# Even filling of a recurrence on TensorE, and reordered seams around a merge stage

**Profile.** One profiled execution on the slowest core, in us unless ns is written; L12 is line 12 of the kernel. 1 busy time (PEld: TensorE's weight loads), 2 busy tenths in 40 slices (PEclk: granted clock), 3 DMA queues, 4 the chain that ended last, 5 costly groups with the idle time before them and its releaser, 6 DMA issues.

```text
span 1774.7 us, 21572 instructions
## 1 busy us (share of the span) xinstructions
PE 1659.4 (94%) x8097; PEld 1377.6 (78%) x8097; DVE 1074.9 (61%) x1202; ACT 785.2 (44%) x954; POOL 277.6 (16%) x259
## 2 busy tenths in 40 slices
PE   8999999999999999999999989819999999999994
PEld 2787888888887888888878868708888888888883
DVE  3546454655423353254363555468898889889887
ACT  4634233334222511211121133327777877777783
POOL 1020202020000100012121210061222123122203
PEclk9999999999999999999999999859999999999997
DMA  8220000110112111143434433378999999999998
GB/s 342 89 72 24 19 24 25 31 30 25 36 42 84 48 48 42 54 137 107 137 96 148 138 107 127 123 272 309 394 391 395 399 386 400 397 397 388 396 378 299
DMA packets 149110, 326.34 MB, mean 184 GB/s; under 512 B 9104, under 2 KB 71216, under 8 KB 148016
## 3 DMA queue, kind: packets, MB, share of 16 engines
q1 hardware_dynamic: 144144, 307.55, 46.9%
q0 software_dynamic: 4896, 17.83, 3.8%
HBM read 300.18 MB, written 25.17 MB: 183 GB/s over the span
## 4 chain that ended last, share of the span: by engine, by line
PE 89%; DVE 6%; ACT 2%; DMA 1%; issue 1%; POOL 0%; SPq 0%; POOLq 0%; DVEq 0%; ACTq 0%
PE bank L1088 10%; PE bank L1090 10%; PE bank L1089 10%; PE bank L1008 7%; PE bank L1009 7%; PE bank L1010 7%; PE bank L831 5%; PE bank L832 5%; PE bank L833 5%; PE bank L742 3%; PE bank L886 2%; PE bank L758 2%; PE bank L1031 2%; PE bank L857 1%; PE bank L1033 1%; PE bank L1032 1%
## 5 line engine op out<-in xcount | busy, mean ns | idle before, releaser
L1891 DVE TENSOR_TENSOR w_lo<-r_w,w_hi 128x2048 fp32r<-128x2048 f32 x186 | 424.3, 2289 | 57.0 <-ACT w_hi L1423 56.9
L1423 ACT CAST w_hi<-r_w 128x2048 fp32r<-128x2048 f32 x186 | 356.7, 1918 | 83.0 <-PE bank L1090 83.0
L1088 PE MATMUL bank<-w_hi,m_x 128*128 128x512 f32 x512 | 206.0, 402 | 1.5 <-ACT m_x L1429 1.5
L1090 PE MATMUL bank<-w_hi,m_x 128*128 128x512 f32 x512 | 200.9, 392 | 0.0
L1089 PE MATMUL bank<-w_lo,m_x 128*128 128x512 f32 x512 | 200.3, 391 | 0.0
L1535 DVE TENSOR_TENSOR wm<-r_v,wm 128x512 fp32r<-128x512 f32 x72 | 59.3, 827 | 190.5 <-ACT wm L1203 190.4
L1203 ACT CAST wm<-r_v 128x512 fp32r<-128x512 f32 x72 | 43.4, 622 | 289.8 <-DMA r_v<-in_w_in 209.0
L1008 PE MATMUL bank<-h_hi,wm 128*128 128x512 f32 x384 | 152.6, 397 | 0.0
L1009 PE MATMUL bank<-h_lo,wm 128*128 128x512 f32 x384 | 149.4, 389 | 0.0
L1010 PE MATMUL bank<-h_hi,wm 128*128 128x512 f32 x384 | 149.4, 389 | 0.0
L831 PE MATMUL bank<-h_hi,wz 128*128 128x512 f32 x352 | 142.8, 406 | 0.0
(11 more groups left out here) (354 smaller groups left out, 3309.9 us busy)
## 6 DMA issues: line engine op xcount, KB each, us to landing
r_w<-in_exp_w SPq DMA_DIRECT2D x192, 1024.0 KB, 7.9
r_v<-in_w_in SPq DMA_DIRECT2D x112, 256.0 KB, 3.0
r_c<-in_ada_w SPq DMA_DIRECT2D x16, 1024.0 KB, 5.4
r_v<-in_w_branch SPq DMA_DIRECT2D x24, 256.0 KB, 6.3
r_w<-in_ada_w SPq DMA_DIRECT2D x4, 1024.0 KB, 7.6
r_a<-in_x SPq DMA_DIRECT2D x8, 512.0 KB, 14.8
moe<-r_w SPq DMA_DIRECT2D x8, 512.0 KB, 4.0
r_v<-in_x SPq DMA_DIRECT2D x8, 512.0 KB, 5.1
```

What stands on the lines that cost most here:

```text
L1088: nc.tensor.matmul(bank[:], x_hi, whi[to][:, k, cut], start=first, stop=False)
L1090: mm = nc.tensor.matmul(bank[:], x_lo, whi[to][:, k, cut], start=False, stop=last)
L1423: nc.scalar.copy(whi[slot(u)], raw[slot(u)]).then_inc(hi_done, 1)
L1891: nc.vector.tensor_tensor(wlo[slot(u)], raw[slot(u)], whi[slot(u)].bitcast(F32), ALU.subtract).then_inc(lo_done, 1)
```

**Timings so far.**

| what | before |
|---|---|
| median of 3 runs | 1776.17 us (1773.99 to 1777.17) |
| profiled execution, its time | 1776.59 us |
| its span | 1774.7 us |
| mean granted TensorE clock | 0.967 |
| TensorE (PE) busy | 1659.4 us, 94% |
| VectorE (DVE) busy | 1074.9 us, 61% |
| ScalarE (ACT) busy | 785.2 us, 44% |
| GpSimd (POOL) busy | 277.6 us, 16% |
| PE's share of the chain that ended last | 89% |
| recurrence of the four heads | about 130 to 547 us of the span |
| fold on VectorE, between `zb` and `v` | 547.6 to 559.6 us |
| merge stage | about 614 to 1024 us |
| output product `y` | from 1030.2 us |
| a 512-column matmul's step in the chain, at high and low clock | 0.23 and 0.43 us |

**Computes.**

```python
def token_mix(h, s0_f, s0_b, ...):
    z = h @ w_in
    z_a, g_a, z_b, u, v, gates = jnp.split(z, splits, axis=-1)
    q, lf_f, lf_b, vv = hgrn_scan_inputs(z_a, lb_f, lb_b)
    o_a, s_f, s_b = hgrn_bidir(q, lf_f, lf_b, vv, s0_f, s0_b)      # recurrence, both directions
    o_a = rmsnorm(o_a, gnorm_w).reshape(...) * jax.nn.silu(g_a)
    o_b = fourier_mix(z_b)
    o_c = spatial_gate(u, v, sgu_w, sgu_b, sgu_norm_w, n_chunks)
    g = jax.nn.sigmoid(gates).reshape(bsz, t_len, N_BRANCH, D_MODEL)
    merged = g[:, :, 0] * (o_a @ w_branch[0]) + g[:, :, 1] * (o_b @ w_branch[1]) + g[:, :, 2] * (o_c @ w_branch[2])
    return merged @ w_out, s_f, s_b

# layer: x = x + g1 * rmsnorm(token_mix(modulate(rmsnorm(x)))), then
#        x = x + g2 * rmsnorm(expert_choice_moe(modulate(rmsnorm(x)), ...))   # 16 experts
```

**Patch.** The units `z` of the recurrence are cut into quarter pieces `zk` (one 128-row tile of the inner dimension, for all its column jobs), and `GAPS` says how many pieces stand in each of ten gaps of a head. Gaps are put between levels 3 and 4 and between the two halves of `kv`. The gate projection `ga` of head 1 is made in head 1 instead of head 2; the count of pieces is 36, 40, 32 and 40 in heads 0 to 3 (36, 32, 40 and 40 before). `prepare` of the next head stands behind level 4 and not before level 3. The fold is cut in two around the first `v` unit. In the merge stage `o_split` of the next branch comes ahead of the conditioning sum of its merge; the 1 MB conditioning load is requested behind the third weight piece of a merge and not behind the first. At the end the output weights are split from the next to last merge on, and the first token tile of the merged operand gets its own buffer `mt_first`, the sum of that half being done on VectorE instead of GpSimd; the last conditioning row is finished on VectorE behind these splits.

```diff
+GAPS = {32: (4, 4, 3, 3, 2, 3, 3, 3, 3, 4), 36: (4, 4, 4, 4, 4, 3, 3, 4, 2, 4), 40: (4, 4, 4, 4, 4, 4, 4, 4, 3, 5)}
...
     for h in range(H):
-        fill = z_units(h + 1) if h + 1 < H else [("z", "u", g, kh) for g in range(4) for kh in range(2)]
-        gate = [("z", "ga", h - 1, kh) for kh in range(2)] if h > 1 else []
-        steps += [("level", h, 0), ("v_turn", h) if h else ("z", "ga", 0, 1), ("level", h, 1), fill[0]]
-        steps += [("ctx_turn", h), ("level", h, 2), fill[1], ("ctx_state", h)] + gate[:1]
+        names = [("ff", h + 1), ("fb", h + 1), ("q", h + 1), ("i", h + 1)] if h + 1 < H else [("u", g) for g in range(4)]
+        if h in (1, 3):
+            names.insert(1, ("ga", {1: 1, 3: 2}[h]))
+        fill = [p for n in names for p in pieces(*n)]
+        if h == 0:
+            fill = pieces("ga", 0)[4:] + fill
+        counts = GAPS[len(fill)]
+        gap = [fill[sum(counts[:i]):sum(counts[:i + 1])] for i in range(len(counts))]
+        steps += [("level", h, 0)] + ([("v_turn", h)] if h else []) + [("level", h, 1)] + gap[0]
+        steps += [("ctx_turn", h), ("level", h, 2)] + gap[1] + [("ctx_state", h), ("level", h, 3)] + gap[2]
+        steps += [("level", h, 4)] + gap[3] + ([("o_turn", h - 1)] if h else [])
         if h + 1 < H:
             steps += [("prepare", h + 1, 0)]
-        steps += [("level", h, 3)] + gate[1:]
-        steps += [("level", h, 4), fill[2]] + ([("o_turn", h - 1)] if h else [])
-        steps += [("level", h, 5), fill[3], ("level", h, 6), fill[4], ("level", h, 7), fill[5], ("k_turn", h)]
+        steps += [("level", h, 5)] + gap[4] + [("level", h, 6)] + gap[5] + [("level", h, 7)] + gap[6] + [("k_turn", h)]
         if h + 1 < H:
             steps += [("prepare", h + 1, 1)]
-        steps += [fill[6], ("kv", h), fill[7]]
+        steps += gap[7] + [("kv", h, 0)] + gap[8] + [("kv", h, 1)] + gap[9]
...
-    steps += [("o_turn", H - 1)] + [("wide", "zb", k) for k in range(NK)] + [("fold",)]
-    steps += [("wide", "v", k) for k in range(NK)]
+    steps += [("o_turn", H - 1)] + [("wide", "zb", k) for k in range(NK)] + [("fold", 0), ("wide", "v", 0), ("fold", 1)]
+    steps += [("wide", "v", k) for k in range(1, NK)]
...
-        if j == 0 and q:
-            steps += [("o_split", b, g) for g in range(4)]
-        if q == len(MERGE) - 1:
-            steps += [("out_split", 0)]
         steps += [("merge", q)] + ([("vv_norm",)] if q == 0 else [])
+        if j == NK - 1 and q + 1 < len(MERGE):
+            steps += [("o_split", b + 1, g) for g in range(4)]
...
-    steps += [("out_split", 1), ("m_split", 0), ("out_split", 2), ("m_split", 1), ("out_split", 3)]
+        if q == len(MERGE) - 2:
+            steps += [("out_hi", 0), ("out_hi", 1), ("out_lo", 0)]
+    steps += [("m_first",), ("out_lo", 1), ("out_hi", 2), ("out_lo", 2), ("m_split", 1), ("out_hi", 3), ("out_lo", 3), ("ada_norm", 7)]
...
-                if i % 3 or i // 3 - 1 not in ADA_AT:
+                if i % 3 < 2 or i // 3 - 1 not in ADA_AT:
...
+                elif kind == "m_first":
+                    act.wait_ge(m_lo_done, MERGE_UNITS)
+                    for ks, merged in ((slice(0, NK - 1), 4 * NK - 3), (slice(NK - 1, NK), 4 * NK - 1)):
+                        act.wait_ge(merged_done, merged)
+                        nc.scalar.copy(mt_first[:, 0, ks, :], mT[:, ks, 0:P]).then_inc(mt_hi_done, 1)
...
+                        if q == len(MERGE) - 1 and j == 0:
+                            dve.wait_ge(*stream.drained(key))
+                            nc.vector.tensor_tensor(mT[:, jj, 0:HALF], mT[:, jj, 0:HALF], gated[0], ALU.add).then_inc(merged_done, 1)
+                            for part, ks in enumerate((slice(0, NK - 1), slice(NK - 1, NK))):
+                                dve.wait_ge(mt_hi_done, part + 1)
+                                nc.vector.tensor_tensor(mt_first[:, 1, ks, :], mT[:, ks, 0:P], mt_first[:, 0, ks, :].bitcast(F32),
+                                                        ALU.subtract).then_inc(mt_lo_done, 1)
```

More of the change, by code:

```diff
@@ L154, in schedule, with pieces @@
     steps += [("ada_turn",), ("modulate",), ("h_split",)]
-    def z_units(h):
-        return [("z", w, h, kh) for w in ("ff", "fb", "q", "i") for kh in range(2)]
+    def pieces(name, h):
+        return [("zk", name, h, kh, k) for kh in range(2) for k in range(4)]
     steps += [("zm", "i", 0, 0), ("zm", "ff", 0, 0), ("c_norm", 0), ("c_norm", 1), ("zm", "i", 0, 1), ("c_turn",)]
-    steps += [("zm", "ff", 0, 1), ("zc", "i"), ("zc", "ff"), ("z", "fb", 0, 0), ("z", "fb", 0, 1), ("z", "q", 0, 0)]
@@ L161, in schedule @@
-    steps += [("prepare", 0, 0), ("z", "q", 0, 1), ("prepare", 0, 1), ("v_turn", 0), ("z", "ga", 0, 0), ("prepare", 0, 2)]
+    steps += [("zm", "ff", 0, 1), ("zc", "i"), ("zc", "ff")] + pieces("fb", 0) + pieces("q", 0)[:4]
+    steps += [("prepare", 0, 0)] + pieces("q", 0)[4:] + [("prepare", 0, 1), ("v_turn", 0)] + pieces("ga", 0)[:4] + [("prepare", 0, 2)]
     for h in range(H):
-        fill = z_units(h + 1) if h + 1 < H else [("z", "u", g, kh) for g in range(4) for kh in range(2)]
-        gate = [("z", "ga", h - 1, kh) for kh in range(2)] if h > 1 else []
-        steps += [("level", h, 0), ("v_turn", h) if h else ("z", "ga", 0, 1), ("level", h, 1), fill[0]]
-        steps += [("ctx_turn", h), ("level", h, 2), fill[1], ("ctx_state", h)] + gate[:1]
+        names = [("ff", h + 1), ("fb", h + 1), ("q", h + 1), ("i", h + 1)] if h + 1 < H else [("u", g) for g in range(4)]
[9 more added lines that the diff above has]
+        steps += [("level", h, 4)] + gap[3] + ([("o_turn", h - 1)] if h else [])
@@ L177, in schedule @@
         steps += [("out", h)]
-    steps += [("z", "ga", H - 1, kh) for kh in range(2)]
-    steps += [("o_turn", H - 1)] + [("wide", "zb", k) for k in range(NK)] + [("fold",)]
-    steps += [("wide", "v", k) for k in range(NK)]
+    steps += pieces("ga", H - 1)
+    steps += [("o_turn", H - 1)] + [("wide", "zb", k) for k in range(NK)] + [("fold", 0), ("wide", "v", 0), ("fold", 1)]
+    steps += [("wide", "v", k) for k in range(1, NK)]
     for g in range(4):
@@ L208, in build @@
     STEPS = schedule()
-    UNITS_Z = [("z",) + st[1:] if st[0] == "zm" else st for st in STEPS if st[0] in ("z", "zm", "wide")]
+    UNITS_Z = [("z",) + st[1:4] if st[0] in ("zm", "zk") else st for st in STEPS
+               if st[0] in ("zm", "wide") or st[0] == "zk" and st[4] == 0]
     z_index = {st: i for i, st in enumerate(UNITS_Z)}
@@ L301, in build @@
         mt_lo = place("mt_lo", AT_V + 2 * D, 2 * D, F32R)[:].rearrange("p (s k t) -> p s k t", s=2, k=NK)
+        mt_first = place("mt_first", AT_V + 6 * D, 2 * D, F32R)[:].rearrange("p (s k t) -> p s k t", s=2, k=NK)
         ident = sb("ident", [P, P])
@@ L425, in build @@
                 S2.plan(("zj", st[1], 0, 2), "act")
-            elif k == "z":
-                if st[3] == 0:
+            elif k == "zk":
+                if st[3] == 0 and st[4] == 0:
                     for j in range(3 if st[1] in ("i", "ff", "fb") else 2):
@@ L438, in build @@
             elif k == "kv":
-                for j in range(4):
-                    S2.plan(st + (j,), "dve")
+                for j in (2 * st[2], 2 * st[2] + 1):
+                    S2.plan(("kv", st[1], j), "dve")
             elif k == "out":
@@ L817, in _ @@
                     mm.then_inc(S2.full, 1)
[L818 to L824, removed]
+                elif kind == "zk":
+                    _, name, h, kh, k = st
+                    unit = ("z", name, h, kh)
+                    u, kx = pair_of(z_index[unit]), 4 * kh + k
+                    if k == 0:
+                        pe.wait_ge(z_lo_done, z_index[unit] + 1)
+                    w_hi, w_lo = wz_hi[u][:, k, :], wz_lo[u][:, k, :]
+                    for j, key in enumerate(z_jobs(unit)):
+                        bank = G.bank(key) if kx else claim(G, key)
                         xh, xl = (h_hi, h_lo) if j < 2 else (hc_hi, hc_lo)
@@ L827, in _ @@
                         cut = slice(base, base + width)
[L828 to L834, removed]
+                        nc.tensor.matmul(bank[:, 0:width], w_hi, xh[:, kx, cut], start=(kx == 0), stop=False)
+                        nc.tensor.matmul(bank[:, 0:width], w_hi, xl[:, kx, cut], start=False, stop=False)
+                        mm = nc.tensor.matmul(bank[:, 0:width], w_lo, xh[:, kx, cut], start=False, stop=(kx == NK - 1))
+                        if kx == NK - 1:
                             mm.then_inc(G.full, 1)
-                    if not kh:
+                    if kx == 3:
                         mm.then_inc(z_used, 1)
@@ L914, in _ @@
                 elif kind == "kv":
-                    h = st[1]
-                    for j in range(4):
-                        bank = claim(S2, st + (j,))
+                    _, h, half = st
+                    for j in (2 * half, 2 * half + 1):
+                        bank = claim(S2, ("kv", h, j))
                         if j == 0:
```

(62 more changed lines are left out.)

**Outcome.** Change in run time: -2.4%.

The kernel after takes 1733.9 us (median of 4 runs, 1732.9 to 1734.3) against 1776.4 us before: a ratio of 0.9762, 95% interval 0.9745 to 0.9779, 42.5 us less. The profiled execution took 1734.29 us with a span of 1732.4 us, 42.3 us under the span before. Every matmul is still there (8097), with the same work in each.

The account below looks back on a forecast made before the run. The prediction took TensorE to set the pace, losing time only in waits and the clock drops behind them: 1776.2 - 30.3 (waits) - 12 (clock) + 5 (new waits), about 1739, given as 1740 us, between 1732 and 1756.

Parts of the forecast that it names:

- fold: At the fold: the v projection's 2.5 us wait goes, and the v split comes some 7 us sooner.
- output product: At the start of the output product: a TensorE wait of 5.2 us is removed.
- the two waits at levels: In two heads of the recurrence: a level's wait for ScalarE, with no fill ahead, 4.3 us, is removed.
- The waits: From recurrence to output product: the named TensorE waits, together 30.3 us, are all removed.
- the state products' second half: In each recurrence head: its wait for VectorE to empty two banks, 11.1 us in four, is removed.
- branch seam: At the second branch seam in the merges: a TensorE wait of 2.9 us is removed.
- The clock: Behind nine waits: time at the lower clock is regained, 12 us of 16 possible, an estimate.
- New waits: Shorter gaps, and head 2 with 32 pieces instead of 40: new waits and their clock cost 5 us.
- The step that failed: In the merges: branch splits are sent ahead of the conditioning sums, among the changes to remove waits; seam wait 2.9 us.
- The output seam: At the output: the product starts within a microsecond of the last merge; fourth weight piece perhaps late by 1 us or so.

**Why the prediction was right, and where it was not.**

The forecast was 1740 us between 1732 and 1756, faster with a chance of 0.93; the kernel took 1733.9 us.

**Main cause.** TensorE sets the pace from the projections to the output product, and the change removes time in which it stood still, together with the half-speed stretches that followed. The larger part lies in the recurrence: with the quarter pieces, the ten gaps and the divided state products alone, on an otherwise old kernel, the time was 1748.5 us, 26.7 us less than before. In the traces the recurrence is 28.0 us shorter, about 18 us of it idle time (19.7 us of named waits gone, 1.5 us new) and the rest busy time, read as clock. Of these 28.0 us the pieces between the two halves of the state products account for 17.0 us, as a kernel without them shows; the other 11.0 us, the two waits at levels above all, were not isolated. The stretch with the fold gave 4.3 us, the merges 4.8 us, the start of the output product 5.7 us.

**The waits.** The forecast named 30.3 us of waits and took them all as removable. All of them went: the state products' second half (11.1 us in four heads), the two level waits (8.6 us), output product (5.2 us), branch seam (2.9 us), fold (2.5 us). That they had a real price was shown for one kind by putting it back: with the halves of the state products joined again, the wait was 11.1 us again and the kernel took 1753.0 us instead of 1733.9 us.

**The clock.** The forecast counted 12 us, of 16 possible, for the stretches at the lower clock behind the waits; it was 15.2 us, by PE's busy time for the same 8097 matmuls (1659.4 against 1644.2 us). The mechanism was right, the size a little low. With the joined state products the granted clock fell at three of four equal waits of 2.8 us (0.91 over 20 us at each of the three, 1.00 at the fourth); with one quarter-unit left between the halves the waits were 1.0 to 1.4 us, the clock stayed at 1.00 at all four, and the kernel took 1740.1 us. The Trainium skill, page "TensorE: Matmul & The Clock Gate", Part 1, says that the clock has two states and that a hardware monitor picks one by how busy the array has lately been, by a look that runs freely of the program. The traces agree as far as they go: the granted clock is 1.00 or, as over 242 to 246 us of the kernel before, 0.50 (1.2 GHz), averages between them come from windows that hold both, and the same wait of 2.8 us brought it down in one head and not in another. That it is the free-running look which decides was not tested.

**New waits.** The forecast took off 5 us for waits that the evened gaps would bring and their clock, mainly in head 2, which now has 32 pieces instead of 40. They were 2.1 us (0.8 and 0.7 us at the level of head 2 that follows the gap of two pieces, as forecast; 0.6 us at the fourth output weight piece), and none of them brought the clock down. The forecast's sum was 1738.9 us, 5.0 us too high: the clock gave 3.2 us more and the new waits took 2.9 us less, while the idle time that is gone, 27.1 us, is 1.1 us short of the named waits (30.3 less 2.1). The last 1.1 us up to 1740 were rounding.

**The step that failed.** The forecast gave the branch seam's gain to the splits being sent ahead of the conditioning sums, and gave no price at all to the 1 MB load being requested behind a merge's third weight piece. The runs show the reverse. With the splits behind the sum again, the kernel took 1733.2 us, no more than the kernel after; with the load behind the first piece as well, 1739.1 us and the wait was 3.2 us; and with the load alone put back, splits still ahead, 1750.3 us. That the time came out all the same is luck as far as this seam goes: the change held both edits. The reason, read from the traces, is in the order of the queue. Its next 1 MB load waits until VectorE has summed the last one. Requested behind the first piece, that wait holds up the other two of the merge's three weight pieces. Requested behind the third, it takes not much less of the queue's time (202.1 against 226.3 us between 700 and 980 us of the two kernels with the splits behind the sum), but the pieces that it holds up are those of the next merge. Before, ScalarE's casts of the merge weights had 289.8 us of idle time ahead of them, 209.0 us of it ended by a landing; after, 209.5 us, most of it (195.7 us) ended by PE freeing a buffer. The first row is of the kernel before, the other two are of the kernel after:

```profile
L1203 ACT CAST wm<-r_v 128x512 fp32r<-128x512 f32 x72 | 43.4, 622 | 289.8 <-DMA r_v<-in_w_in 209.0
```

```profile
L1211 ACT CAST wm<-r_v 128x512 fp32r<-128x512 f32 x72 | 44.2, 618 | 209.5 <-PE bank L1018 195.7
...
L1554 DVE TENSOR_TENSOR wm<-r_v,wm 128x512 fp32r<-128x512 f32 x72 | 49.5, 692 | 143.3 <-ACT wm L1211 142.2
```

These are rows of section 5 of the page (line, engine, operation, forms, count; busy us, mean ns; idle us before, and what ended most of it). Where the stream waits for a buffer's release, its loads are early enough, and no late landing pushes the engine's later work. In the trace before, the high parts for the second branch seam began at 888.4 us, right behind casts of which the first had waited 13.3 us for its landing, and the low parts, behind row and sum, came 2.9 us late. After, ScalarE did them at 853.7 us, as soon as the branch product before was done.

**The output seam.** The forecast said that the output product would start within a microsecond of the last merge and that its fourth weight piece might be late by 1 us. It started 0.7 us behind, and the piece was 0.6 us late. At the fold it said that the first low part of `v` would come some 7 us sooner: it came 4.5 us behind the fold's start and not 11.9 us, 7.3 us sooner. Both were read from the traces alone and not isolated in a run.

**What to carry to other kernels.**

Fill gaps to the length of the chain that runs beside them, in pieces small enough to be placed: here two or three quarter-units between the halves of the state products removed 17.0 us from the recurrence, and one quarter-unit already spared the clock. A gap's price is the wait plus, in most cases here, the half-speed stretch behind it. Cutting the four waits from 11.1 to 4.5 us in all saved 12.9 us, and cutting the last 4.5 us saved 6.2 us, so the first microsecond or two of a 2.8 us wait were worth more than the last.

A request that waits for an engine's work stands better behind requests that don't wait and are needed sooner. A queue that issues its requests in order turns a slow side task into a wait of the main stream: the same reordering of compute was worth nothing or cost 11.2 us, depending on where the 1 MB requests stood.

**What was not expected of the hardware.**

Waits of equal length don't cost the same. The 2.8 us wait of the state products brought the clock down in heads 0, 1 and 2 of the kernel before and not in head 3; in the kernel with the halves joined, in heads 0, 1 and 3 and not in head 2. Windows of the kernel before around the waits of head 0 and head 3 show it (the clock is the third number from the end), and between them one that lies wholly at the lower level:

```profile
190.00:210.00 20.00, 17.21 (x113) 15.95 (x113) 7.27 (x18) 3.25 (x6) 1.44 (x5) 0.91 0.05 14
...
242.00:246.00 4.00, 4.00 (x14) 3.52 (x15) 3.92 (x8) 0.71 (x2) 0.00 (x0) 0.50 0.00 0
...
470.00:490.00 20.00, 17.22 (x108) 15.28 (x108) 5.63 (x16) 3.12 (x6) 0.00 (x0) 1.00 0.10 27
```

Such a kernel's time is also less steady: the four runs with the halves joined spread over 6.2 us, those of the kernel after over 1.4 us. The mean granted clock of each run goes with it: 0.974 in the two quicker runs with the halves joined (1750.4 and 1750.6 us) and 0.971 in the two slower (1755.4 and 1756.6 us), 0.976 or 0.977 in all four of the kernel after. Three thousandths of 1750 us are 5.3 us, about the distance between the pairs, so the clock accounts for the spread as far as these rounded values tell. Which waits brought it down in the slower runs is not known, as only one execution of each kernel was profiled.
